# A two-block transformer kernel: constants and lower bounds set up inside the first norm, memory keys inside the third, the mixer's input projection as seven block products, residual rows ahead of late weights

**Trace summary.** The page is one execution under the profiler, slowest core; times in us unless marked ns, Lnnn a source line. Parts: engine busy times, 40 slices in busy tenths (PEclk is TensorE's granted clock), DMA queues, the critical chain, the costliest instruction groups (busy, mean ns, idle before and its releaser), DMA issues. The chain is left out here.

```text
span 4223.9 us, 50918 instructions
## 1 busy us (share of the span) xinstructions
PE 3746.4 (89%) x22006; PEld 2397.0 (57%) x22006; DVE 1906.2 (45%) x2512; ACT 797.6 (19%) x1070; POOL 145.7 (3%) x168
## 2 busy tenths in 40 slices
PE   6999999899999999979979964599997839999996
PEld 3444478445667777658744432488886724444442
DVE  4334434324677677764322957655654550000001
ACT  2000000212444443440120035011011200000001
POOL 0000000000000000000000001110110000000000
PEclk9999999999999999989989985699998959999998
DMA  3011110200000000002021103310101236878876
GB/s 126 35 50 45 45 80 0 100 35 30 31 31 31 31 31 31 36 1 100 19 96 40 40 20 95 122 39 21 39 20 71 82 128 250 326 296 316 323 298 219
DMA packets 83412, 393.62 MB, mean 93 GB/s; under 512 B 17936, under 2 KB 45840, under 8 KB 64656
## 3 DMA queue, kind: packets, MB, share of 16 engines
q1 hardware_dynamic: 78608, 373.91, 23.1%
q0 software_dynamic: 4608, 16.78, 1.5%
HBM read 344.00 MB, written 46.66 MB: 92 GB/s over the span
## 5 line engine op out<-in xcount | busy, mean ns | idle before, releaser
L1105 PE MATMUL ps<-sb_ht,sb_ring 128*128 128x512 f32 x1664 | 720.4, 592 | 6.1 <-PEq L154 4.6
L1105 PEld LDWEIGHTS ps<-sb_ht,sb_ring 128*128 128x128 f32 x1664 | 314.5, 190 | 398.6 <-issue 398.6
L2692 PE MATMUL ps<-sb_zt,sb_scr 128*128 128x512 f32 x1024 | 442.3, 592 | 1.1 <-ACT sb_scr L2756 1.1
L347 PE MATMUL ps<-sb_scr 128*128 128x256 f32 (+1 forms) x1088 | 342.2, 470 | 10.7 <-DVE sb_scr L770 10.7
L2692 PEld LDWEIGHTS ps<-sb_zt,sb_scr 128*128 128x128 f32 x1024 | 194.5, 190 | 245.8 <-issue 244.4
L347 PEld LDWEIGHTS ps<-sb_scr 128*128 128x128 f32 x1088 | 208.3, 192 | 136.4 <-issue 105.2
L1208 PEld LDWEIGHTS ps<-sb_ring,sb_ht 128*128 128x128 f32 x2048 | 231.2, 192 | 7.7 <-issue 7.7
L2692 PE MATMUL ps<-sb_ring,sb_scr 128*128 128x512 f32 x512 | 227.1, 597 | 9.0 <-DMA sb_ring<-in_expert_gate 6.4
L1208 PE MATMUL ps<-sb_ring,sb_ht 128*128 128x128 f32 x2048 | 231.3, 275 | 0.0
L2782 DVE TENSOR_SCALAR sb_scr<-ps,sb_par 128x1024 f32<-128x1024 f32 x16 | 20.5, 1284 | 449.7 <-PE ps L2692 449.7
L347 PE MATMUL ps<-sb_ht,sb_scr 128*128 128x512 f32 (+1 forms) x576 | 201.7, 497 | 0.0
(11 more groups left out here) (414 smaller groups left out, 5489.3 us busy)
## 6 DMA issues: line engine op xcount, KB each, us to landing
sb_ring<-in_expert_gate SPq DMA_DIRECT2D x32, 2048.0 KB, 14.2
sb_zt<-in_expert_up SPq DMA_DIRECT2D x32, 2048.0 KB, 17.6
sb_zt<-in_expert_down SPq DMA_DIRECT2D x32, 2048.0 KB, 7.7
sb_ring<-in_hgrn_heads SPq DMA_DIRECT2D x16, 1536.0 KB, 6.8
sb_ring<-in_pool_in SPq DMA_DIRECT2D x8, 2048.0 KB, 8.4
sb_zt<-rwkv_operands SPq DMA_DIRECT2D x16, 768.0 KB, 5.1
sb_ring<-in_mix_in SPq DMA_DIRECT2D x5, 2048.0 KB, 8.1
sb_scr<-in_x SPq DMA_DIRECT2D x16, 512.0 KB, 12.0
```

Of the source, the lines that this page charges most:

```text
L347: last = nc.tensor.matmul(out, lhsT=lhs[:, k, :], rhs=rhs[:, k, :], start=k == 0 and not add, stop=k == kt - 1, skip_group_check=add)
L1105: last = nc.tensor.matmul(M.ps[:, unit, half * 512:(half + 1) * 512], lhsT=w[:, k, cols], rhs=M.ht[:, k, half * 512:(half + 1) * 512], sta ...
L2692: last = nc.tensor.matmul(M.ps[:, unit, j * 512:(j + 1) * 512], lhsT=lhs[:, k, :], rhs=ww[:, k, :], start=k == 0, stop=k == KD - 1)
```

**Old kernel.**

| what | us |
|---|---|
| time, median of 3 | 4222.88 |
| profiled execution, its time | 4225.71 |
| its span | 4223.9 |
| PE busy | 3746.4 (89%) |
| DVE busy | 1906.2 (45%) |
| ACT busy | 797.6 (19%) |
| first norm: first square to last copy into `sb_ht` | 21.43 to 46.02 |
| third norm and the norm's close | 2109.9 to 2143.4 |
| memory keys, to the last copy | 2144 to 2174.0 |
| mixer projection, to its last tap | 2175 to 2462.5 |
| attention's DVE part | 2465.7 to 2509.3 |

**Reference program.**

```python
def rms_norm(x, g):
    y = x * lax.rsqrt(jnp.mean(x * x, axis=-1, keepdims=True) + EPS)
    return y * g

# first block: two layers
p = softmax(hgrn_lower_bounds, axis=0)            # (2, 2048)
lbs = cumsum(p, axis=0) - p[0:1]                  # lower bounds of the second layer
h = x
for layer in range(2):
    hn = rms_norm(h, norm_g[layer])
    y = pool_mixer(hn, ...) if layer == 0 else hgrn2_mixer(hn, ..., lbs[layer], ...)   # both end in (...) @ w_out
    h = h + y
x = rms_norm(h, final_g)

# second block
h = rms_norm(x, norm_mix_g)
p = h @ w_in                                      # (1024, 1024) @ (1024, 2560)
q, pc, pr = split(p, [256, 256 + 768])
mem_n = rms_norm(mem, norm_mem_g)                 # (256, 1024)
k, v = mem_n @ w_mk, mem_n @ w_mv                 # (256, 256) each
o_att = softmax attention of q over k, v (4 heads of 64)
val, gate = split(pc, 2)                          # 384 each
u = conv1d(val * sigmoid(gate), 31 taps, depthwise) + conv_b   # then a norm and silu
pf = pr + mu[0] * (previous token - pr) + mu[1] * (next token - pr)   # 1536 wide, feeds rwkv7
x = x + concat([o_att, o_conv, o_rwkv]) @ w_out
x = x + expert_choice_ffn(rms_norm(x, norm_ffn_g), ...)
out = rms_norm(x, final_norm_g)
```

**Change tried.** The setup of constants and the lower bounds move into the first norm stage, before and behind its rows. The memory keys and values move into the third norm stage: their products stand on PE ahead of the transposes of that norm. The mixer's projection takes pairs of feature tiles and forms each pair by seven products of half the inner dimension, with sums of weights and of activations made on DVE and the products added up on DVE; ACT takes over one of three operations of the time shift; 16 of the 93 taps move to the attention stage. In the output projections the residual rows are loaded ahead of the late weights, with a semaphore for each row tile.

```diff
+LATE_TAPS = 16
...
+class MemoryKeys:
...
+    def sync(self, sp):
+        for t in range(2):
+            sp.dma_start(self.rows[:, t, :], self.mem[t * P:(t + 1) * P, :]).then_inc(self.rows_in, 16)
...
+    def vector_out(self, dve):
+        nc, M = self.nc, self.M
+        dve.wait_ge(self.k_mm, 1)
+        nc.vector.tensor_copy(M.kt, M.ps[:, 2, 0:2 * MEM].rearrange("p (a n) -> p a n", a=2)).then_inc(self.done, 1)
+        dve.wait_ge(self.v_mm, 1)
+        nc.vector.tensor_copy(M.vm, M.ps[:, 3, 0:2 * MEM].rearrange("p (a n) -> p a n", a=2)).then_inc(self.done, 1)
...
+    def tensor(self, pe):
...
+        pe.wait_ge(self.copied, 2)
+        W.wait(pe, n0)
+        w = slot_view(M, n0 % 2, KD, 2 * MEM)
+        for a in range(2):
+            for k in range(KD):
+                last = nc.tensor.matmul(M.ps[:, 2, a * MEM:(a + 1) * MEM], lhsT=w[:, k, a * P:(a + 1) * P],
+                                        rhs=mt[:, k, :], start=k == 0, stop=k == KD - 1)
+        last.then_inc(self.k_mm, 1)
+        for a in range(2):
+            for k in range(KD):
+                last = nc.tensor.matmul(M.ps[:, 3, a * MEM:(a + 1) * MEM], lhsT=mt[:, k, a * P:(a + 1) * P],
+                                        rhs=w[:, k, MEM:2 * MEM], start=k == 0, stop=k == KD - 1)
+        last.then_inc(self.v_mm, 1)
+        pe.wait_ge(self.v_mm, 1)
+        pe.sem_inc(W.used, 1)
+        pe.wait_ge(self.done, 2)
...
+class Setup:
...
+    def sync_first(self, sp):
+        sp.dma_start(self.M.con[:, :], self.arrays[1]).then_inc(self.con_in, 16)
+        sp.dma_start(self.M.par[:, :], self.arrays[0]).then_inc(self.par_in, 16)
+    def sync_last(self, sp):
+        sp.dma_start(self.floats, self.arrays[2]).then_inc(self.mask_in, 16)
+    def scalar_last(self, act):
+        act.wait_ge(self.step, 3)
+        self.nc.scalar.activation(self.w[:, 16:48], self.w[:, 16:48], ACT.Exp).then_inc(self.ex, 1)
+    def vector_first(self, dve):
+        self.nc.vector.memset(self.M.eps, EPS).then_inc(self.eps, 1)
+        dve.wait_ge(self.par_in, 16)
+    def vector_last(self, dve):
+        nc, M, w = self.nc, self.M, self.w
...
+        dve.wait_ge(self.mask_in, 16)
+        nc.vector.tensor_copy(M.hmask[:, :], self.floats).then_inc(self.masks, 1)
+        dve.wait_ge(self.ex, 1)
...
+        dve.wait_ge(self.masks, 1)
...
+            if memory:
+                memory.sync(sp)
+            if setup:
+                setup.sync_first(sp)
             if final:
                 sp.dma_start(M.gain_row, final[0].to_broadcast([P, D])).then_inc(gain_in, 16)
             for t in range(TT):
...
                     sp.dma_start(final[1][t * P:(t + 1) * P, :], M.h[:, t, :]).then_inc(rows_out, 16)
...
+            if setup:
+                setup.sync_last(sp)
             for n, src in prefetch:
                 dma_chunk(sp, M, W, n, n % 2, src)
             if store is not None or final:
...
                 nc.scalar.activation(M.normed[:, t, :], M.h[:, t, :], ACT.Copy, scale=norm.rstd(t)
                                      ).then_inc(scaled, 1)
+            if setup:
+                act.wait_ge(setup.eps, 1)
+            if memory:
+                memory.scalar(act)
             if final:
                 for t in range(TT):
                     before.scalar(nc, act, t, None)
...
                 if t + 1 < TT:
                     norm.scalar(nc, act, t + 1, ready)
                 scale(t)
+            if setup:
+                setup.scalar_last(act)
         @block.vector
         def _(dve):
...
                     M.ps[:, t % 4, :].rearrange("p (k n) -> p k n", k=KD),
                     gain.unsqueeze(2).to_broadcast([P, KD, P]), ALU.mult).then_inc(copied, 1)
+            if setup:
+                setup.vector_first(dve)
+            if memory:
+                memory.vector_scale(dve)
             if final:
                 for t in range(TT):
                     before.vector(nc, dve, t)
                 dve.wait_ge(gain_in, 16)
                 first_norm(0)
                 first_norm(1)
+            if memory:
+                memory.vector_gain(dve)
             for t in range(TT):
                 if final and t + 2 < TT:
                     first_norm(t + 2)
                 norm.vector(nc, dve, t)
+                if memory and t == 1:
+                    memory.vector_out(dve)
                 if t >= 2:
                     copy(t - 2)
             copy(TT - 2)
             copy(TT - 1)
+            if setup:
+                setup.vector_last(dve)
         @block.tensor
         def _(pe):
+            if setup:
+                pe.wait_ge(setup.con_in, 16)
+            if memory:
+                memory.tensor(pe)
             for t in range(TT):
                 pe.wait_ge(scaled, t + 1)
                 if t >= 4:
...
     with nc.Block() as block:
         @block.sync
         def _(sp):
-            for n in range(n0, n0 + chunks):
-                if n in M.sent:
-                    continue
-                if n - n0 < 2:
+            for n in range(n0, n0 + 2):
+                if n not in M.sent:
                     dma_chunk(sp, M, W, n, n % 2, w_out[n - n0])
-                else:
-                    sp.dma_start(place(n), w_out[n - n0]).then_inc(late_in[n % 2], 16)
-                if n == n0 + 1:
-                    for t in range(TT):
-                        sp.dma_start(M.h[:, t, :], residual[t * P:(t + 1) * P, :]).then_inc(rows_in, 16)
-            if n0 + 1 in M.sent:
-                for t in range(TT):
-                    sp.dma_start(M.h[:, t, :], residual[t * P:(t + 1) * P, :]).then_inc(rows_in, 16)
+            for t in range(TT):
+                sp.dma_start(M.h[:, t, :], residual[t * P:(t + 1) * P, :]).then_inc(rows_in[t], 16)
+            for n in range(n0 + 2, n0 + chunks):
+                sp.dma_start(place(n), w_out[n - n0]).then_inc(late_in[n % 2], 16)
             if chunks == 4:
                 for j in range(2):
                     sp.wait_ge(late_in[j], 16)
...
             t1(0)
             t2_t3(0)
             t4(0)
-            dve.wait_ge(rows_in, 16 * TT)
             for u in range(UNITS):
                 A11, A12, _, _ = a_blocks(u)
                 a, b, c, d = banks(u)
                 u2, m = KEPT[u % 3], 9 * u
                 dve.wait_ge(p2_mm, u + 1)
+                if u < TT // 2:
+                    for t in range(2 * u, 2 * u + 2):
+                        dve.wait_ge(rows_in[t], 16)
                 tt(rows(u, 0, 0), rows(u, 0, 0), a, ALU.add).then_inc(mixed, 1)
                 dve.wait_ge(p5_mm, u + 1)
                 dve.wait_ge(row_sums, 4 * u + 1)
...
+def conv_tap(nc, M, dve, done, k, a, before=0):
+
+    x = M.u[:, a, k:k + T]
+    w = M.p("conv_w").rearrange("p (a k) -> p a k", a=CT)[:, a, k:k + 1]
...
+        if k > before:
+            dve.wait_ge(done[a], k - before)
+        nc.vector.scalar_tensor_tensor(M.conv[:, a, :], x, w, M.conv[:, a, :], ALU.mult,
+                                       ALU.add).then_inc(done[a], 1)
...
+    B11, B12, B21, B22 = (M.ht[:, k:k + 4, t:t + 512] for k in (0, 4) for t in (0, 512))
+    TS = [B12] + [c(4 * 512, 4) for _ in range(3)]
...
+    PAIRS, RW0 = 10, 4
...
         @block.tensor
         def _(pe):
...
+            def p1(q):
+                if q % 2 == 0:
+                    W.wait(pe, n0 + q // 2)
+                if q >= 2:
+                    pe.wait_ge(first, q - 1)
+                block_product(nc, banks(q)[0], blocks(q)[0], B11).then_inc(p1_mm, 1)
+            p1(0)
+            for q in range(PAIRS):
+                a11, a12, a21, a22 = blocks(q)
+                S1, S2, S3, S4 = WS
+                T1, T2, T3, T4 = TS
+                a, b, c, d = banks(q)
+                if q + 1 < PAIRS:
+                    p1(q + 1)
+                if q >= 2 and q % 2 == 0:
+                    pe.wait_ge(p3_mm, q)
+                    pe.sem_inc(W.used, 1)
+                pe.wait_ge(w_sums, 4 * q + 2)
+                pe.wait_ge(h_sums, 3)
+                block_product(nc, b, S2, T2).then_inc(p6_mm, 1)
+                pe.wait_ge(w_sums, 4 * q + 3)
+                if q >= 2:
+                    pe.wait_ge(mixed, 5 * (q - 2) + 4)
+                block_product(nc, c, S3, T3).then_inc(p7_mm, 1)
+                if q >= 2:
+                    pe.wait_ge(mixed, 5 * (q - 2) + 5)
+                block_product(nc, d, S1, T1).then_inc(p5_mm, 1)
+                pe.wait_ge(kept, q + 1)
+                block_product(nc, a, a12, B21, True).then_inc(p2_mm, 1)
+                pe.wait_ge(h_sums, 4)
+                pe.wait_ge(mixed, 5 * q + 2)
+                block_product(nc, c, a22, T4, True).then_inc(p4_mm, 1)
+                pe.wait_ge(w_sums, 4 * q + 4)
+                pe.wait_ge(mixed, 5 * q + 3)
+                block_product(nc, d, S4, B22, True).then_inc(p3_mm, 1)
+            pe.wait_ge(p3_mm, PAIRS)
+            pe.sem_inc(W.used, 1)
         @block.scalar
         def _(act):
...
```

(232 more changed lines are left out.)

145 lines of the change are left out of this document (59 added, 86 removed).

**Outcome.** New time over old: 0.9887, so faster.

The changed kernel takes 4178.09 us (median of 4 runs, 4176.37 to 4181.09) against 4223.68 us before: 45.6 us less, a ratio of 0.9887 (95% interval 0.9874 to 0.9899). Its profiled execution took 4177.7 us with a span of 4175.9 us, against 4223.9 us. PE (the matrix engine) is busy 3715.8 us, 30.6 less, and DVE (the vector engine) 1956.8 us, 50.6 more; ACT is the scalar engine.

A forecast was written before the change was run, and what follows sets the result against it. PE was taken to bound the mixer's projection, loads and chains of waits between ACT, DVE and PE the other places. Savings of 22 (30 less 8 in attention), 15, 9 and 7 sum to 53 us: 4170 us, range 4150 to 4190.

The forecast's parts named there:

- the main term: Mixer's projection: 28 products in place of 32 for each pair of feature tiles, 258 us, 30 saved.
- the five terms: Mixer's projection 30 us saved, attention 8 lost, third norm and memory keys 15 saved, first norm 9 saved, residual rows 7 saved.
- the feared stall of PE behind a convolution tap: Mixer: taps ahead of sums PE needs make rounds 30 us instead of 24, attention 15 more; about 4234 us; slower 0.01.
- Taps in attention: Attention: 16 taps are 19.4 us of DVE, its gaps take more than half, 8 us charged.
- The step that failed: Attention: DVE's gaps take more than half of the taps' 19.4 us, so 8 us are charged.
- Third norm with the memory keys: Third norm and memory keys joined: 53 of 68 us left, 15 saved.
- The step that DVE waits for both memory products: Joined third norm: DVE waits in order for both, about 16 us of PE, before the third row tile goes on.
- the loads and the start overlap: Third norm and memory keys, 37 and 31 us apart: joined, their loads and start overlap; 53 of 68 us left.
- Residual rows: Output projections: PE's wait behind the sum that follows these rows shrinks, 7 us saved.
- The step that was mis-sized: Output projections: PE waited 10.7 us behind the sum after the residual rows, 5.5 in the longest case; 7 saved.
- First norm: First square starts near 9 us instead of 21.4; bounds and mask copy cost 4 at the end; 9 saved.

**Why the prediction was right, and where its terms missed.**

The forecast was 4170 us, 53 us less; it came to 4178.09, 45.6 less, inside the range of 4150 to 4190. The direction and the main term were right. Three of the five terms were mis-sized: one saving was 8 us too small, another 7 too large, and a cost 7 too small. That the first of these hides one of the other two in the sum is luck.

**The main cause.** The mixer's input projection, the product that makes 20 tiles of 128 features, is formed by seven block products in place of eight; that gives the largest part of the gain. Forecast: 30 us, as PE bounds it and does 28 products for a pair of tiles in place of 32. Measured: from PE's first product to attention's first maximum 258.9 us in place of 290.9, 32.0 less. PE was busy 242.0 of 242.0 us at a granted clock of 0.99, in rounds of 24.0 us, just as a round of the pool layer takes; DVE, busy 180.1 of them, kept up, and the feared stall of PE behind a convolution tap (one multiply and add of DVE, 1.2 us) never came. The tail behind the last product was 16.9 us, 4 longer than before. With the plain products alone put back, and the taps with them, the kernel took 4201.4 us: this stretch was 33.7 us longer and attention 13.4 shorter, 20.3 in all. In four other runs with the same products and the same taps the stretch took 259.0 or 259.1 us each time.

**Taps in attention: forecast 8 us lost, measured 14.9.** Sixteen of the 93 taps were moved into attention. The step that failed took DVE's work beyond its gaps as the whole cost. It is about half: with two taps in a tile and PE at the higher clock a tile takes 5.67 us in place of 4.78, 7 us over eight tiles. But one tap was put between the copy of a tile's output and the reciprocal of the next, so each tile ran through PE, copy, tap, reciprocal and scaling in a ring without slack. The granted clock of the stretch fell from 0.90 to 0.74, and a tile whose transposes run at the lower level takes 7.15 us. With both taps ahead of the copy attention took 49.1 us at a clock of 0.92, and the kernel 4169.6 us. The Trainium skill (TensorE: Matmul & The Clock Gate, "HAM oscillation — how this bites in real kernels") describes a kernel that waits for loads, in which each short burst behind a wait starts at the low clock. The trace shows the like in most tiles, with waits for DVE: PE waited some 2 us ahead of most tiles' transposes, which took 1.97 us in five tiles of eight, 1.09 in one and between the two in the rest, and from the third tile on the last products ahead of such a wait were at the higher clock again. With no taps in it attention took 45.8 us, but the mixer's tail grew by 19.3, and the kernel took 4185.9 us: the move still pays.

**Third norm with the memory keys: forecast 15 us saved, measured 8.3.** The two stages were joined into one. The step that DVE waits for both memory products held (6.2 us idle at each). What failed was "the loads and the start overlap". In the kernel before, only the 512 KB gain row stood behind 4 MB of weights sent ahead (10.3 us to land), and the memory rows, loaded a stage later, landed in 3.8 us. In the joined stage the memory rows themselves stand behind the 4 MB, land after 10.9 us, and everything waits for them. With 2 MB of those weights sent behind them they landed in 6.1 us, the stage took 53.3 us in place of 60.4, and the kernel 4172.0 us; against 68.75 us before, that is the 15 us of the forecast, though 1.5 of it came from PE's clock in the first memory product. The Trainium skill (DMA: Bandwidth & Descriptors, "Queues, rings and completion order") says that on each DMA engine descriptors are consumed in ring order; the trace agrees, 3.8, 6.1 and 10.9 us behind 0, 2 and 4 MB.

**Residual rows: forecast 7 us saved, measured 15.1.** In the output projections the rows are now loaded ahead of the late weights, and DVE waits for two tiles of them in place of eight. The step that was mis-sized took two thirds of PE's waits behind one sum, 10.7 us in all. All of them came back and more: DVE had waited 11.7, 1.9 and 7.6 us for the rows in the three projections, and the first units became 7.6, 2.1 and 5.3 us shorter. Part of what goes beyond PE's waits fits its clock, since a stall also cost the products behind it: over the first 125 us of the pool layer's projection the granted clock was 0.96 before, and 0.99 over the first 118 after; that share wasn't measured by itself. With the order of loads and the single wait both put back they were 14.5 us longer again. With the new order kept but a single wait for all eight rows the pool layer kept its 7.6 us and the other two lost theirs: the order gives the gain where late weights stood ahead of the rows, and the wait by pairs gives it where the rows came first already.

**First norm: forecast 9 us saved, measured 9.0.** The setup of constants moved into this stage. The first square starts 13.0 us sooner, and bounds and mask cost 4 at the end. No run undid this part alone; in the six runs with the same stage PE's first product behind it started at 36.1 to 38.0 us, 8.8 to 10.7 sooner than before.

Without the two misses that cost, 7 us each, and with the residual rows at their 15 us, the spans would have differed by some 62 us.

**What to carry to other kernels.**

When work moves into the gaps of another stage, ask not only whether the engine has the time, but where in its order the work stands: off the ring that ties the engines together the same sixteen operations cost 5 us in place of 15. When two stages are joined, look at what the queue holds at the moment of their start; large loads for later belong behind the small ones that the stage begins with. And a single semaphore for a set of tiles costs what the last one lacks when only the first is needed: 7.6 us in two projections here.

**What the runs showed of the hardware that was not expected.**

- Sixteen DVE operations changed the granted clock of PE in attention from 0.90 to 0.74, and moving eight of them brought it to 0.92 with no change in PE's own work. This stretch also differs between runs of the same attention code: 59.3 us in the changed kernel, 56.3 with the mixer's weights sent later, 60.0 with the single wait for the rows.
- PE ran 242 us without a wait while DVE was busy for 180.1 of them; its rounds took 24.0 us (one of them 24.4), as the same products in the pool layer do.
- One 2 MB load ahead of a small one cost it 2.3 us (6.1 against 3.8), the second another 4.8 (10.9 against 6.1): they had been issued 3.4 to 3.8 us ahead of it, so the first had in part landed by then.
